# Forgetting attention: forget gates as a 65th contraction row, turned heads taken out by two engines, forget logits from rounded parts

### Which function is being tuned?

```python
def shared_kv(h, norm_g, w_kvf, b_f, k_norm_g):
    s = rms_norm(h, norm_g)
    kvf = s @ w_kvf                                  # keys 1024, values 1024, forget logits 16
    k = kvf[..., :D_MODEL].reshape(B, S, B_HEADS, B_HEAD_DIM)
    v = kvf[..., D_MODEL:2 * D_MODEL].reshape(B, S, B_HEADS, B_HEAD_DIM)
    f = kvf[..., 2 * D_MODEL:]
    k = rms_norm(k, k_norm_g).transpose(0, 2, 1, 3)
    log_f = jax.nn.log_sigmoid((f + b_f).astype(jnp.float32))
    cum_log_f = jnp.cumsum(log_f, axis=1).transpose(0, 2, 1)
    ...
def mixer_b(x, k, v, cum_log_f, w_in, q_norm_g, w_out):
    q, gate = jnp.split(x @ w_in, 2, axis=-1)
    q = rms_norm(q per head, q_norm_g)
    ...
        logits = q @ k.T * scale + cum_log_f[query] - cum_log_f[key]     # 16 heads of 64
        p = softmax(where(causal, logits, NEG_INF))
    ...
    return (o * sigmoid(gate)) @ w_out
```

### What does the change do?

The running sum `ncum` of the forget gates is copied by two DMAs into partition 64 of the keys of all 16 heads, and a row of ones is set into partition 64 of the queries; every head now lies in partitions 0 to 63, so the keys need a second tile (`k_more`), and a logit tile is one product over 65 partitions. The selector `sel` goes. Turned even heads are copied out by VectorE, odd heads by ScalarE, which moves them from partitions 64 to 127 down to 0 to 63. The forget weight is split into two rounded parts, and the forget logits are three sums of eight products of rounded parts. The forget logits, the gate chain and the turning of keys and queries stand earlier in the order of TensorE, VectorE and ScalarE, two groups of heads at a time with a projection unit between; the last value chunk goes to the banks of `U`; one half unit of the gate projections moves ahead of the first item. GpSimd writes the zeros of `qz` after the last item's logits.

```diff
-BESIDE1 = [[0], [1], [2], [3], [4, 6], [5], [7]]
-AHEAD1 = [("bi", 2, 0), ("bi", 2, 0), ("bi", 2, 1), ("bi", 2, 1), ("bi", 3, 0), None, None]
+BESIDE1 = [[0, 1], [2], [3], [4], [6], [5], [7]]
+AHEAD1 = [("bi", 2, 0), ("bi", 2, 1), ("bi", 2, 1), ("bi", 2, 1), ("bi", 3, 0), None, None]
...
+            pool.memset(qz[HD:HD + 1, :, :], 1.0).then_inc(s_zero, 1)
+            pool.wait_ge(ncum_ready, 1)
+            pool.dma_start(kT[HD:HD + 1, :, :], ncum[0:KC, :]).then_inc(s_ncum, 16)
+            pool.dma_start(k_more[HD:HD + 1, :, :], ncum[KC:HEADS, :]).then_inc(s_ncum, 16)
+            pool.wait_ge(l_filled, item_no(N_I1 - 1))
             pool.memset(qz[:, :, :], 0.0).then_inc(s_zero, 1)
...
+            act.wait_ge(f_z, 1)
+            act.activation(fe[0:HEADS, :], fa[0:HEADS, :], ACT.Exp).then_inc(f_e, 1)
             ahead(("bi", 0, 0))
+            act.wait_ge(f_z, 2)
+            act.activation(fe[0:HEADS, :], fa[0:HEADS, :], ACT.Ln).then_inc(f_e, 1)
             root("K", 2 * HEADS)
-            for n in range(2, 4):
-                evac_part(QKVG[n], pair(n))
+            evac_part(QKVG[2], pair(2))
+
+            def odd_heads(name, dest, g, gain):
+
+                act.wait_ge(t_filled, filled((name, g)))
+                act.activation(dest(g, 1), turned_heads(name, g, 1), ACT.Copy, scale=gain[HD:P, :]).then_inc(odd_done, 1)
+
+            g_k = sml[:, G_K:G_K + 1]
+            ahead(("bi", 1, 0))
+            for g in range(2):
+                odd_heads("kT", four_keys, g, g_k)
+            evac_part(QKVG[3], pair(3))
+            for g in range(2, 4):
+                odd_heads("kT", four_keys, g, g_k)
             ahead(("kv", 2, 0))
             root("Q", 2 * HEADS)
-            ahead(("kv", 2, 1))
-            act.wait_ge(f_z, 1)
-            act.activation(fe[0:HEADS, :], fa[0:HEADS, :], ACT.Exp).then_inc(f_e, 1)
             evac_part(("kv", 2), side)
-            act.wait_ge(f_z, 2)
-            act.activation(fe[0:HEADS, :], fa[0:HEADS, :], ACT.Ln).then_inc(f_e, 1)
+            act.wait_ge(s_ncum, 32)
+            for g in range(2):
+                odd_heads("qT", four_queries, g, gq)
+            ahead(("kv", 3, 0))
+            for g in range(2, 4):
+                odd_heads("qT", four_queries, g, gq)
...
-            dve.tensor_copy(sel, ident[:, 0:HEADS].unsqueeze(2).to_broadcast([P, HEADS, P]))
...
+            order(dve.tensor_copy(wf2[:, :, 0:HEADS], wf))
+            dve.tensor_tensor(wf2[:, :, HEADS:2 * HEADS], wf, wf2[:, :, 0:HEADS].bitcast(F32),
+                              ALU.subtract).then_inc(f_wf, 1)
...
             ahead(("kv", 1, 1))
-            dve.wait_ge(proj_out, proj(("kv", 1)))
-            head_norm(k_t, "K", ("bi", 0, 0))
-            ahead(("bi", 1, 1))
-            dve.wait_ge(proj_out, proj(("bi", 1)))
-            head_norm(q_t, "Q", ("kv", 2, 0))
-
-            order(dve.memset(sq_t[:, :, :], 0.0))
             dve.wait_ge(t_filled, filled(("fT", 0)))
...
+            dve.wait_ge(proj_out, proj(("kv", 1)))
+            head_norm(k_t, "K", ("bi", 0, 0))
             dve.wait_ge(f_e, 2)
...
             dve.tensor_tensor_scan(ncum[0:HEADS, :], ones2[0:HEADS, :], fa[0:HEADS, :], 0.0, ALU.mult, ALU.subtract).then_inc(ncum_ready, 1)
+
+            def even_heads(name, dest, g, gain):
+
+                dve.wait_ge(t_filled, filled((name, g)))
+                dve.tensor_scalar(dest(g, 0), turned_heads(name, g, 0), gain[0:HD, :], None, ALU.mult).then_inc(t_done, 1)
+
+            g_k = sml[:, G_K:G_K + 1]
+            ahead(("bi", 1, 0))
+            for g in range(2):
+                even_heads("kT", four_keys, g, g_k)
+            ahead(("bi", 1, 1))
+            for g in range(2, 4):
+                even_heads("kT", four_keys, g, g_k)
+            dve.wait_ge(proj_out, proj(("bi", 1)))
+            head_norm(q_t, "Q", ("kv", 2, 0))
+            ahead(("kv", 2, 1))
+            dve.wait_ge(s_ncum, 32)
+            for g in range(2):
+                even_heads("qT", four_queries, g, gq)
             ahead(("kv", 3, 0))
...
+            for g in range(2, 4):
+                even_heads("qT", four_queries, g, gq)
             ahead(("kv", 3, 1))
...
-                            last = pe.matmul(dst, q, kT[:, kp, keys], start=True, stop=forget is None and mask is None)
-                            if forget is not None:
-                                last = pe.matmul(dst, sel[:, forget, :], ncum[:, keys], start=False, stop=mask is None)
+                            if forget is None:
+                                last = pe.matmul(dst, q, kT[:, kp, keys], start=True, stop=mask is None)
+                            else:
+                                r = slice(0, HD + 1)
+                                last = pe.matmul(dst, q[r, :], keys_of(forget)[r, keys], start=True, stop=mask is None)
...
+            def forget_rows():
+
+                pe.wait_ge(f_wf, 1)
+                bank = fill(("fT", 0))
+                for kc in range(KC):
+                    w_f = [wf2[:, kc, n * HEADS:(n + 1) * HEADS] for n in range(2)]
+                    for n, (w, part) in enumerate(((w_f[0], x_hi), (w_f[0], x_lo), (w_f[1], x_hi))):
+                        last = pe.matmul(bank[0:HEADS, 0:S], w, part[:, kc, :],
+                                         start=n == 0 and kc == 0, stop=n == 2 and kc == KC - 1)
...
+            def turn_heads(name, rows, groups):
+
+                for g in groups:
+                    before = odd_no(name, g) - 2
+                    if before > 0:
+                        pe.wait_ge(odd_done, before)
+                    bank = fill((name, g))
...
                     if n == 2:
                         pe.wait_ge(t_done, filled(("nB", 3)))
+                        forget_rows()
...
                         if n == 1 and hf == 0:
                             turn_rows("nB", h, start=2)
+                        if n == 3 and hf == 0:
+                            pe.wait_ge(v_ready, NT + 1)
+                            turn_heads("kT", k_t, range(2))
...
-            for n, part in enumerate((x_hi, x_lo)):
-                for kc in range(KC):
-                    last = pe.matmul(bank[0:HEADS, 0:S], wf[:, kc, :], part[:, kc, :].bitcast(F32),
-                                     start=n == 0 and kc == 0, stop=n == 1 and kc == KC - 1)
...
+            turn_heads("kT", k_t, range(2, 4))
 
             for hf in range(2):
                 beside_unit(("kv", 2), hf, True, x_hi, x_lo)
-            pe.wait_ge(v_ready, NT + 1)
-            turn_heads("kT", k_t)
-            beside_unit(("kv", 3), 0, False, x_hi, x_lo)
             pe.wait_ge(v_ready, NT + 2)
-            turn_heads("qT", q_t)
-            beside_unit(("kv", 3), 1, False, x_hi, x_lo)
+            turn_heads("qT", q_t, range(2))
+            pe.wait_ge(proj_out, proj(("bi", 1)))
+            up_unit(("kv", 3), 0, pair(0), x_hi, x_lo)
+            turn_heads("qT", q_t, range(2, 4))
+            up_unit(("kv", 3), 1, pair(0), x_hi, x_lo)
```

More of the change, by code:

```diff
@@ L253, in program @@
         maskb = sb("maskb", [P, N_MASK, P], BF16)
-        wf = sb("wf", [P, KC, HEADS])
-        wr = sb("wr", [P, KC, N_EXP])
-        wr2 = sb("wr2", [P, KC, 2 * N_EXP], F32R)
+        wf2 = sb("wf2", [P, KC, 2 * HEADS], F32R)
+        wr2 = wf2[:, :, 0:2 * N_EXP]
         ss = sb("ss", [P, NT])
@@ L291, in program @@
         sq_t = slab(4).rearrange("p (t n) -> p t n", t=NT)
[L292 to L296, removed]
+        k_more = slab(5).rearrange("p (h n) -> p h n", h=KC)
+        fz, fa, fe, ncum = [qz[:, i, :] for i in range(4)]
+        wf = kT[:, 0, 0:KC * HEADS].rearrange("p (k n) -> p k n", k=KC)
+        wr = kT[:, 1, 0:KC * N_EXP].rearrange("p (k n) -> p k n", k=KC)
+        gq = slab(3, 1)
         diag = pr[:, :, 0:P]
@@ L394, in program @@
         ncum_ready = sem("ncum_ready")
+        s_ncum = sem("s_ncum")
+        f_wf = sem("f_wf")
+        odd_done = sem("odd_done")
         l_filled = sem("l_filled")
@@ L480, in layer_gain, with keys_of, four_keys, four_queries @@
             return sml[:, at:at + KC]
+        def keys_of(head):
+            return kT[:, head, :] if head < KC else k_more[:, head - KC, :]
+        def four_keys(g, half):
+            part = kT if g < 2 else k_more
+            return part[0:HD, 4 * (g % 2) + half:4 * (g % 2) + 4:2, :]
+        def four_queries(g, half):
+            return qz[0:HD, 4 * g + half:4 * g + 4:2, :]
+        def turned_heads(name, g, half):
+            return T[half * HD:(half + 1) * HD, T_BANK[name, g], :].rearrange("p (k n) -> p k n", k=2)
+        def odd_no(name, g):
+            return (0 if name == "kT" else 4) + g + 1
         def token_tile(g):
@@ L563, in _ @@
             pool.dma_start(cst[:, P:N_CST], cst_d[:, P:N_CST]).then_inc(s_rest, 16)
-            pool.dma_start(wf[:, :, :], kv_f.rearrange("(kc p) n -> p kc n", p=P)).then_inc(s_wf, 16)
```

(86 more changed lines are left out.)

### What did one profiled run look like?

One profiled execution on the slowest core, in us unless ns is written; L12 is line 12 of the kernel. 1 busy time (PEld: TensorE's weight loads), 2 busy tenths in 40 slices (PEclk: granted clock), 3 DMA queues, 4 the chain that ended last, 5 costly groups with the idle time before them and its releaser, 6 DMA issues.

```text
span 2459.8 us, 28622 instructions
## 1 busy us (share of the span) xinstructions
PE 2397.8 (97%) x11408; PEld 1981.3 (81%) x11408; DVE 1709.5 (70%) x1500; ACT 1404.8 (57%) x1344; POOL 9.3 (0%) x13
## 2 busy tenths in 40 slices
PE   8999999998899999999999999989999999999998
PEld 7788888787788888888888888867878888787887
DVE  6655555845788888888888888866466556646655
ACT  5444444543667777777777777755545444564442
POOL 1000000000000000000000000000000000000000
PEclk9999999998999999999999999999999999999999
DMA  7455554423699999999999999945325554433552
GB/s 271 150 175 173 204 186 162 170 82 146 266 349 358 341 361 354 351 355 357 343 362 353 355 350 359 355 175 204 120 109 188 189 183 187 171 118 139 197 189 103
DMA packets 81684, 587.86 MB, mean 239 GB/s; under 512 B 9200, under 2 KB 9328, under 8 KB 10896
## 3 DMA queue, kind: packets, MB, share of 16 engines
q1 hardware_dynamic: 80752, 582.11, 64.0%
q0 software_dynamic: 800, 3.92, 0.4%
HBM read 584.94 MB, written 1.05 MB: 238 GB/s over the span
## 4 chain that ended last, share of the span: by engine, by line
PE 91%; DVE 5%; ACT 2%; issue 1%; DMA 0%; SPq 0%; DVEq 0%; ACTq 0%
PE U L1481 14%; PE U L1483 14%; PE U L1482 14%; PE Y L1481 13%; PE Y L1483 13%; PE Y L1482 13%; DVE w_lo L915 2%; PE Y L1694 2%; PE T L1723 1%; PE Y L1840 1%; PE Y L1847 1%; PE T L1919 1%; PE T L1620 1%; ACT w_hi L585 1%; PE U L1709 1%
## 5 line engine op out<-in xcount | busy, mean ns | idle before, releaser
L915 DVE TENSOR_TENSOR w_lo<-raw,w_hi 128x2048 fp32r<-128x2048 f32 x215 | 491.4, 2290 | 236.7 <-ACT w_hi L585 236.6
L1481 PE MATMUL U<-w_hi,x_hi 128*128 128x512 f32 x1520 | 597.7, 393 | 11.7 <-DVE w_lo L915 6.2
L1483 PE MATMUL U<-w_lo,x_hi 128*128 128x512 f32 x1520 | 593.7, 391 | 0.0
L1482 PE MATMUL U<-w_hi,x_lo 128*128 128x512 f32 x1520 | 593.5, 390 | 0.0
L585 ACT ACTIVATE w_hi<-raw 128x2048 fp32r<-128x2048 f32 x215 | 411.5, 1920 | 251.9 <-PE Y L1483 129.3
L1298 DVE TENSOR_TENSOR w_lo<-arena,w_hi 128x2048 fp32r<-128x2048 f32 x192 | 438.7, 2293 | 76.0 <-ACT w_hi L803 76.0
L803 ACT ACTIVATE w_hi<-arena 128x2048 fp32r<-128x2048 f32 x192 | 368.0, 1917 | 118.1 <-PE U L1483 69.0
L1481 PE MATMUL Y<-w_hi,t_hi 128*128 128x512 f32 x1000 | 397.4, 397 | 3.2 <-DVE t_lo L1319 1.8
L1483 PE MATMUL Y<-w_lo,t_hi 128*128 128x512 f32 x1000 | 391.1, 391 | 0.0
L1482 PE MATMUL Y<-w_hi,t_lo 128*128 128x512 f32 x1000 | 389.9, 390 | 0.0
L1298 DVE TENSOR_TENSOR w_lo<-raw,w_hi 128x2048 fp32r<-128x2048 f32 x144 | 329.3, 2293 | 51.5 <-ACT w_hi L803 51.4
(11 more groups left out here) (226 smaller groups left out, 1777.8 us busy)
## 6 DMA issues: line engine op xcount, KB each, us to landing
arena<-in_w_expert SPq DMA_DIRECT2D x192, 1024.0 KB, 6.7
raw<-in_w_expert SPq DMA_DIRECT2D x144, 1024.0 KB, 6.6
raw<-in_w_layer SPq DMA_DIRECT2D x126, 1024.0 KB, 4.8
raw<-in_w_first SPq DMA_DIRECT2D x89, 1024.0 KB, 4.8
arena<-in_mem SPq DMA_DIRECT2D x2, 1024.0 KB, 5.5
arena<-in_gv POOLq DMA_DIRECT2D x1, 1536.0 KB, 11.2
h<-in_x SPq DMA_DIRECT2D x2, 512.0 KB, 5.9
out<-xr SPq DMA_DIRECT2D x2, 512.0 KB, 2.6
```

The lines of the kernel that those rows point to most:

```text
L915: dve.tensor_tensor(w_lo[:, s, :], raw[:, s, :], w_hi[:, s, :].bitcast(F32), ALU.subtract).then_inc(lo_ready, 1)
L1481: pe.matmul(acc, a_hi, b_hi, start=first, stop=False)
L1482: pe.matmul(acc, a_lo, b_hi, start=False, stop=False)
L1483: return pe.matmul(acc, a_hi, b_lo, start=False, stop=last)
```

### How long did it take before?

| what | value |
|---|---|
| time, median of 3 runs | 2460.28 us (2458.33 to 2462.0) |
| profiled execution: time, span | 2461.55 us, 2459.8 us |
| TensorE matmul busy | 2397.8 us (97%) |
| VectorE busy | 1709.5 us (70%) |
| ScalarE busy | 1404.8 us (57%) |
| mean granted TensorE clock | 0.991 |
| chain that ended last | TensorE 91%, VectorE 5%, ScalarE 2% |
| 471 to 508 us: TensorE, VectorE, ScalarE busy | 34.46, 31.00, 13.82 us |
| 508 to 578 us (attention): TensorE, VectorE, ScalarE busy | 67.38, 26.89, 38.12 us |

### What was predicted before the run?

The prediction took TensorE to set the end where the change acts; 10.8 + 4.1 + 3.6 - 3 = 15.5 us gained, so 2445 us, range 2440 to 2453.

### Faster or slower?

The kernel now needs 0.74% less time.

The changed kernel took 2442.7 us (median of 4 runs, 2440.26 to 2445.46), the kernel before 2461.07 us (4 runs, 2458.33 to 2462.0): ratio 0.9926, 95% interval 0.9914 to 0.9938, or about 18 us less.

A forecast was written before the change was run, and what follows sets the result against it.

The forecast's parts named there:

- The forget product, 10.8 us forecast: In each logit tile on TensorE, the forget product's removal saves 0.225 us in 48 tiles, 10.8 us.
- The 65th row free: In the remaining query-key product, a 65th row adds no columns, so nothing was charged for it.
- The forget logits, 4.1 us forecast: On TensorE, nearly 7.0 us become 24 rounded products of 0.12 us, 2.9 us: gain 4.1 us.
- The waits that go, 3.6 us forecast: TensorE's waits for turned heads (2.1 us) and first softmax item (1.5 us) should go, a projection half lying between.
- The charge of 3 us for earlier deadlines: Heads wanted earlier: 2 us for the query norm on VectorE, 1 us for ScalarE's table loads and evacuations between softmax items.
- The gate chain ahead of the key norm: VectorE and ScalarE wait for it, delivering keys, queries, weight splits some 20 us late: about 2465 us; slower 0.03.

### Why was the prediction right, and where its sum was off?

**What sets the time.** The gain of about 18 us is TensorE's own work and idle time taken out of a stretch where TensorE runs nearly without a break up to the router at its end, whose 20.4 us did not change. By the two traces, from the end of the key projection to the first product of the experts, 169.39 us became 150.61: 10.8 us are the 48 forget products of the logit tiles, 4.0 us the forget logits, 2.5 us the turning of keys and queries with its waits, 1.5 us a wait for the first exponential. The main cause is the forget product. With it alone taken out of the kernel before (so that the forget gates were missing from the logits), the stretch became 10.2 us shorter and the time 0.9968 of before (0.9957 to 0.9978; 10.1 us less between executions at the same mean granted clock of 0.991), with no reordering at all.

**The forget product, 10.8 us forecast: right.** It was read from the distance of starts, 0.23 us, and not from the 0.39 us that the row shows as duration, which overlaps with its neighbours; 48 times the duration would have given 18.7 us. In the later items, where eight such products fell away per item, the cycle went from 9.38 to 7.60 us, that is 8 x 0.22. Its shortening could have uncovered the maximum and the exponential. In the later items it did not: no wait appeared there, as those steps run beside a projection half and the product with the values, and these did not get shorter. In the first item it did by a little: with the product alone taken out, the wait for the first exponential grew from 1.5 to 2.0 us, and the second half unit ahead of that item then removed it.

**The 65th row free: right.** A product over 65 partitions takes 0.44 us, as the one over 128 does, and what follows it starts 0.28 us later, against 0.27.

**The forget logits, 4.1 us forecast: right.** They went from 6.91 to 2.88 us. With full-precision products put back into the changed kernel the stretch became 4.2 us longer and the waits of 1.1 us for a weight split and 0.9 us for the query norm stayed as they were. One full-precision product of 256 columns took 0.43 us (eight starts from 471.19 to 474.65), one of rounded parts 0.116 us. The Trainium skill, "FP8 and Floating Point Precision", section "TensorE Precision Notes", says that true FP32 makes four passes through the array; the trace comes near it, with a ratio of 3.7.

**The waits that go, 3.6 us forecast: right in kind.** They were 2.1 and 0.4 us for copies of turned heads and 1.5 us for the first exponential, 4.0 in all.

**The charge of 3 us for earlier deadlines: the step that missed.** The prediction took 2 us for a late query norm and 1 us for ScalarE's table loads and evacuations. Measured was a single wait of 0.9 us for the query norm; ScalarE made TensorE wait nowhere in the stretch. The query norm took 10.8 us on VectorE and TensorE's two projection units between 476.32 and 487.33 took 11.0, so the cover was nearly exact, as forecast; the norm began 1.2 us after the first of them, behind the copies of the last key heads, and that is the wait. The charge on top was a guess, and ScalarE's part of it was not read from any row. Besides, the net gain of turning, 2.5 us, is more than the waits that went less the one that came (2.5 - 0.9 = 1.6): turning with fewer breaks also takes less of TensorE, without its waits 3.4 us instead of 4.3. Waits and turning netted 4.0 us where the sum had 3.6 - 3 = 0.6. That is why the sum said 15.5 and the stretch gave 18.8. The gate chain ahead of the key norm, named as the strongest way to end slower, by some 20 us, cost nothing: the key heads were turned without any wait.

**What was not seen at all: the price of a wait.** In the prediction, and in the expectations of two experiments, a wait cost its own length. With the old order of half units put back, a wait of 1.9 us returned and the stretch grew by 5.3 us; with the odd heads copied by VectorE, a wait grew by 2.6 us and the stretch by 5.2. In both traces the granted clock stands at 0.50 of full speed for 6.8 us during or after the idle time (the lower of its two levels, 1.2 GHz), and the products behind it take 0.63 us instead of 0.39. The Trainium skill, "TensorE: Matmul & The Clock Gate", section "HAM oscillation — how this bites in real kernels", describes idle gaps between bursts of matmuls that bring the engine back to its low clock. The two traces agree in that, although the gap of 1.9 us is shorter than those of that section's example. It did not happen each time: the kernel before idled 1.5 us at the first exponential, and 2.0 us with the forget product taken out of it, and both went on at 1.00. What else decides it these traces do not show. So splitting the copies between two engines, and the second half unit ahead of the first item, are worth 5 us each in this stretch when their absence lets the clock fall, as in these traces, and 2.6 and 1.9 us, the lengths of the waits, as an estimate, when it does not. Which of the two a given execution gets is open: each kernel has one trace here.

The single terms rest on one trace per kernel; the timed intervals of the experiments are 5 to 10 us wide and only bound them. The clock also falls elsewhere: the profiled execution with the odd heads copied by VectorE was 5.2 us longer in the stretch and still ended 0.5 us earlier than that of the changed kernel, at a mean clock of 0.991 against 0.989.

### What carries over to other kernels?

Where one engine runs without a break, count the change on that engine by distances between starts, and then ask of every earlier deadline whether the work in front of it fits into the cover: two projection units of 11.0 us, for a norm of 10.8 us that began 1.2 us after the first of them, left a wait of 0.9 us. A small additive term of an attention logit can ride in an unused contraction row; the product that carried it alone cost nearly as much as the query-key product (0.23 and 0.27 us between starts). Where the clock fell with it, an idle time of TensorE of 1.9 us cost 5.3 us, and one of 3.5 us cost 6.2, so a short wait is worth covering. Ends of executions at different mean clocks hide a gain of a few us; the same stretch of two traces, or executions at the same mean clock, show it.

### What did the runs show of the hardware?

With idle times of 1.9 and 3.5 us the granted clock fell to 0.50 for about 6.8 us each; in the first only after TensorE was at work again (idle until 509.4, clock down from about 511.3), in the second while it still idled; after idle times of 1.5 and 2.0 us in two other traces it stayed at 1.00. ScalarE moved 64 partitions of 512 elements from the upper to the lower half of the partitions at 0.63 us a copy (1.26 us for two), VectorE took 0.76 us for the same.
